# The first expert in two token halves, and three more weight loads ahead of the routing

**Profiler page.** The page is one execution under the profiler, slowest core; times in us unless marked ns, Lnnn a source line. Parts: engine busy times, 40 slices in busy tenths (PEclk is TensorE's granted clock), DMA queues, the critical chain, the costliest instruction groups (busy, mean ns, idle before and its releaser), DMA issues.

```text
span 1270.4 us, 17084 instructions
## 1 busy us (share of the span) xinstructions
PE 1175.4 (93%) x7027; PEld 594.7 (47%) x7027; DVE 289.1 (23%) x613; ACT 167.4 (13%) x360; POOL 134.9 (11%) x200
## 2 busy tenths in 40 slices
PE   8899999999989999899999899999799997999874
PEld 4664777855534444344443344443344442344332
DVE  3750996324210211101011011011002111011102
ACT  2201212202110111011011010011110110110001
POOL 4440787120000000000000000000000000000000
PEclk9999999999998999989999799999899999999886
DMA  9969424843999999999999999999999999999995
GB/s 354 325 237 362 160 87 184 317 168 150 377 412 420 421 420 421 420 421 401 421 421 421 420 421 409 420 421 421 421 411 420 420 420 421 421 415 421 421 420 225
DMA packets 88659, 465.93 MB, mean 367 GB/s; under 512 B 12467, under 2 KB 13624, under 8 KB 39428
## 3 DMA queue, kind: packets, MB, share of 16 engines
q1 hardware_dynamic: 86756, 460.27, 89.3%
q0 software_dynamic: 1568, 4.46, 1.1%
q10 hardware_dynamic: 256, 0.09, 0.0%
HBM read 463.72 MB, written 3.16 MB: 367 GB/s over the span
## 4 chain that ended last, share of the span: by engine, by line
PE 51%; SPq 30%; DMA 14%; issue 2%; DVE 2%; ACT 1%; POOL 1%; DVEq 0%; ACTq 0%; POOLq 0%
SPq L567 30%; DMA ring_w<-in_w_exp_out 10%; PE psum L779 8%; PE psum L1108 7%; PE psum L1211 4%; PE psum L1104 4%; PE psum L794 3%; PE psum L1113 3%; PE psum L727 2%; DMA ring<-in_w_ada 2%; PE psum L1213 2%; PE psum L750 2%; PE psum L1037 2%; PE psum L851 1%; PE psum L1245 1%
## 5 line engine op out<-in xcount | busy, mean ns | idle before, releaser
L1108 PE MATMUL psum<-ring_w,xe 128*64 128x512 f32 x960 | 210.8, 595 | 2.8 <-DMA ring_w<-in_w_exp_in 2.7
L1954 DVE TENSOR_SCALAR row_a<-psum 128x512 f32<-128x512 f32 (+1 forms) x37 | 22.1, 597 | 617.0 <-PE psum L1127 446.7
L1113 PE MATMUL psum<-ring_w,xe 128*32 128x256 f32 x1536 | 108.5, 429 | 40.9 <-DMA ring_w<-in_w_exp_in 37.2
L1108 PEld LDWEIGHTS psum<-ring_w,xe 128*64 128x64 f32 x960 | 66.7, 137 | 138.6 <-issue 127.2
L1213 PE MATMUL psum<-ring_w,aT 128*64 128x512 f32 x480 | 117.0, 611 | 4.5 <-DMA ring_w<-in_w_exp_out 4.2
L1104 PE MATMUL psum<-ring_w,xe 128*128 128x512 f32 x256 | 113.8, 597 | 3.1 <-DMA ring_w<-in_w_exp_in 3.0
L618 POOL TENSOR_SCALAR small<-small 128x1 f32<-128x1 f32 x6 | 1.5, 256 | 973.5 <-ACT row_g L1569 960.6
L1113 PEld LDWEIGHTS psum<-ring_w,xe 128*32 128x32 f32 x1536 | 49.1, 119 | 96.4 <-DMA ring_w<-in_w_exp_in 59.6
L1502 ACT ACTIVATE row_b<-row_a 128x512 f32<-128x512 f32 (+1 forms) x37 | 20.5, 554 | 535.3 <-DVE row_a L1954 535.3
L779 PE MATMUL psum<-hT,ring 128*128 128x256 f32 x384 | 88.0, 384 | 0.0
L779 PEld LDWEIGHTS psum<-hT,ring 128*128 128x128 f32 x384 | 71.7, 190 | 13.6 <-issue 4.6
(11 more groups left out here) (314 smaller groups left out, 1062.1 us busy)
## 6 DMA issues: line engine op xcount, KB each, us to landing
ring_w<-in_w_exp_in SPq DMA_DIRECT2D x256, 1024.0 KB, 26.0
ring_w<-in_w_exp_out SPq DMA_DIRECT2D x128, 1024.0 KB, 26.2
ring<-in_w_ada SPq DMA_DIRECT2D x12, 2048.0 KB, 14.2
ring<-in_w_in SPq DMA_DIRECT2D x7, 2048.0 KB, 12.6
ring<-in_w_out SPq DMA_DIRECT2D x2, 2048.0 KB, 9.6
ring<-in_w_in SPq DMA_DIRECT2D x2, 1024.0 KB, 18.0
ring<-in_w_att_out SPq DMA_DIRECT2D x1, 2048.0 KB, 8.1
ring<-in_w_glu SPq DMA_DIRECT2D x1, 2048.0 KB, 7.7
```

Of the source, the lines that this page charges most:

```text
L1108: mm = pe.matmul(bank[b][64 * n:64 * n + 64, :], rows[:, k, :], w[:, FF * b + 512 * n:FF * b + 512 * n + 512], start=k == 0, stop=False, t ...
L1113: mm = pe.matmul(bank[0][32 * n:32 * n + 32, 256 * b:256 * b + 256], rows[:, k, :], w[:, FF * b + 256 * n:FF * b + 256 * n + 256], start=k ...
```

**Starting point.**

| | before |
|---|---|
| median of 3 runs | 1271.22 us (1268.46 to 1273.89) |
| span of the profiled execution | 1270.4 us |
| PE busy | 1175.4 us (93%), 7027 records |
| DVE, ACT, POOL busy | 289.1, 167.4, 134.9 us |
| read from HBM | 463.72 MB, mean 367 GB/s over the span |
| expert loads, issue to landing | 26.0 us (in), 26.2 us (out), medians |

**Task.**

```python
x = x + gt1 * rms_norm(mixer_out, g_post_mix)
h = rms_norm(x, g_pre_ffn) * (1.0 + sc2) + sh2
logits = h @ w_router + b_router              # 256 x 32
top_val, top_idx = lax.top_k(logits, 4)       # 4 of 32 experts for each token
gates = jax.nn.softmax(top_val, axis=-1)
# for each expert e, on the tokens that chose it:
gu = xb @ w1[e] + b1[e]                       # 1024 -> 2048
g, up = minimum(gu[:, :1024], 7), clip(gu[:, 1024:], -7, 7)
act = (up + 1.0) * g * sigmoid(1.702 * g)
y = act @ w2[e] + b2[e]                       # 1024 -> 1024
out[token] += gate * y
x = x + gt2 * rms_norm(out, g_post_ffn)
```

**Modification.** Place 0 becomes two 64-row parts, one for each token half, both on 64-column tiles. A part takes only the tokens of its half (up to 64; more go the way of the overflow). For expert 0 the reference's routing has 10 and 13 tokens in the halves, and 21 for expert 1. Expert 1 gets a key of its own, so that it is always in place 1, which is now an H: the group "QQHH" is "HQQH". With its number fixed, loads 12, 13 and 14 (place 1 in) go out behind `glu_ready`, in the mixer; the rest of expert 1 doesn't wait for `order_ready`. To make room, `rT` and `y_sb` move to other parts of the work buffer.

On PE, all eight steps of the first half come ahead of all eight of the second, the first six of them woven between the turn, logits, ranks and gather of the second half; the unread matmuls there go. `up_first(a, k)` frees its slot only with a = 1. ACT gets `rows_first`, DVE `first_rows`. The tests for overflow get longer.

```diff
-CAP = {"F": 96, "B": P, "H": P // 2, "Q": P // 4}
+CAP = {"F": P, "B": P, "H": P // 2, "Q": P // 4}
-GATHERS = ["F", "QQHH", "HHH", "QBQ", "HHH", "QBQ", "HHH", "QBQ", "HHH", "QBQ", "HQQ"]
+GATHERS = ["F", "HQQH", "HHH", "QBQ", "HHH", "QBQ", "HHH", "QBQ", "HHH", "QBQ", "HQQ"]
...
-    key = np.where(e == 0, 65536.0, -e)
+    key = np.where(e < 2, 65536.0 / (1 + e), -e)
...
+                if name == "glu":
+                    sp.wait_ge(glu_ready, 1)
+                    for n in range(12, SLOTS):
+                        load(n, second)
+            expert_at = {0: first, 1: second}
+            for n in range(SLOTS, len(LOADS)):
                 p = LOADS[n][0]
-                if p and p not in expert_at:
+                if p not in expert_at:
+                    sp.wait_ge(order_ready, 1)
...
+            def gather_first(a):
+                pe.wait_ge(pick_ready, a + 1)
+                pe.wait_ge(normed, TT + a + 1)
+                for r in range(2):
+                    for k in range(4):
+                        mm = pe.matmul(bank[6 + r][:, UNIT * k:UNIT * k + UNIT], h2[:, a, (4 * r + k) * P:(4 * r + k + 1) * P],
+                                       pick[:, 0, a, 0:UNIT], start=True, stop=True)
+                    mm.then_inc(gathered, 1)
...
+            def up_first(a, k, halves=(0, 1)):
+                pe.wait_ge(xe_in, 2 * a + 1 + k // 4)
+                w, free = arrived(0, "in", k)
+                for b in halves:
+                    for n in range(2):
+                        mm = pe.matmul(bank[2 * a + b][64 * n:64 * n + 64, :], xe[:, 0, k, UNIT * a:UNIT * a + UNIT],
+                                       w[:, FF * b + 512 * n:FF * b + 512 * n + 512], start=k == 0, stop=False,
+                                       tile_position=(0, 64 * n), skip_group_check=True)
+                if a:
+                    mm.then_inc(free, 1)
...
+            tokens("wo1", 1, aoT, between=ranks_of_first_half)
+            gather_first(0)
+            up_first(0, 0)
+            up_first(0, 1, (0,))
+            turn_x1(1)
+            up_first(0, 1, (1,))
+            logits(1)
+            up_first(0, 2)
+            up_first(0, 3)
+            ranks_of_second_half()
+            up_first(0, 4)
+            gather_first(1)
+            up_first(0, 5)
...
+            up_first(0, 6)
+            up_first(0, 7)
+            turn_rows()
+            for k in range(8):
+                up_first(1, k)
+                if k == 2:
+                    by_place()
+                if k == 4:
+                    first_bias(0)
+            first_bias(1)
             pe.wait_ge(order_ready, 2)
             for r in range(len(ROUNDS_AT[0])):
                 gather(next(gathers), bank[4 + r])
-            turn_pick(0, 0)
...
             turn_act(0, 0)
             turn_act(0, 1)
-            turn_pick(0, 1)
+            turn_pick(0)
```

`down_first` has, for each step, the 64-column matmuls of both parts (eight instead of four and eight smaller ones). In `combine(0)` each part adds to the sums of its own token half alone. DVE's `gates(0)` moves behind the copies of the turned x, `gates(1)` behind the ranks' `pos`, and the overflow test behind the copy that gives `order_ready`:

```diff
             largest(0)
-            gates(0)
+            first_rows(0)
             weighed_y(1, 1)
             new_x(1)
...
+            gates(0)
             largest(1)
...
+            first_rows(1)
```

More of the change, by code:

```diff
@@ L77 @@
 XE_W = max(WIDTH)
-BY_SIZE = [p for kind in "FBHQ" for p in range(NE) if KIND[p] == kind]
+BY_SIZE = [0, 1] + [p for kind in "BHQ" for p in range(2, NE) if KIND[p] == kind]
 N_BIG, N_HALF = KIND.count("B"), KIND.count("H")
@@ L572, in _ @@
                 load(n, first)
+            second = slice(1, 2)
             for name, s in (("glu", 1), ("so", 2), ("wo0", 3), ("wo1", 0)):
@@ L783, in features, with tokens @@
                 mm.then_inc(fill_done, 1)
[L785 removed]
+            def tokens(name, a, lhs, merged=False, between=None):
                 s = MIX.index(name) % MIX_SLOTS
@@ L795, in tokens @@
                                    start=k == 0, stop=k == KD - 1)
+                    if k == 4 and between is not None:
+                        between()
                 mm.then_inc(fill_done, 1)
@@ L1012, in _ @@
             logits(0)
-            tokens("wo1", 1, aoT)
-            pe.wait_ge(mask_ready, 1)
-            pe.matmul(bank[3][:, 0:NE], tri, msk[:, 0, :], start=True, stop=True, skip_group_check=True)
-            for v in (slice(NE, 2 * NE), slice(2 * NE, 3 * NE)):
-                pe.matmul(bank[3][:, v], ones, msk[:, 0, :], start=False, stop=False, skip_group_check=True)
-            unread(5, bank[2])
-            turn_x1(1)
-            logits(1)
-            unread(4, bank[2])
-            pe.wait_ge(mask_ready, 2)
@@ new lines, in first_bias @@
+            def first_bias(a):
+                pe.wait_ge(sel_ready, 1)
+                pe.wait_ge(b1_ready, 2)
+                for b in range(2):
+                    mm = pe.matmul(bank[2 * a + b], sel[:, 0, 0:P], b1_hl[:, 512 * b:512 * b + 512], start=False, stop=True,
+                                   skip_group_check=True)
+                mm.then_inc(up_done, 1)
+            tokens("wo1", 1, aoT, between=ranks_of_first_half)
+            gather_first(0)
+            up_first(0, 0)
+            up_first(0, 1, (0,))
@@ L1049, in _ @@
+            turn_x1(1)
[7 more added lines that the diff above has]
+            up_first(0, 5)
             pe.wait_ge(pos_ready, 1)
-            pe.matmul(bank[7][0:1, 2 * NE:3 * NE], cst[0:NE, C_E:C_E + 1], pos[0:NE, :], start=True, stop=True
+            pe.matmul(bank[5][0:1, 0:NE], cst[0:NE, C_E:C_E + 1], pos[0:NE, :], start=True, stop=True
@@ L1051, in _, with turn_rows @@
                       ).then_inc(order_done, 1)
+            def turn_rows():
+                pe.wait_ge(rg_ready, 1)
+                pe.wait_ge(xe_in, 2 * TT)
+                for a in range(TT):
+                    mm = pe.transpose(bank[6][0:2 * NE, a * P:(a + 1) * P], rg[:, a, :], ident)
+                mm.then_inc(rg_turned, 1)
             def by_place():
@@ L1464, in normal_x1, with rows_first @@
                 act.activation(h2[:, a, :], xs[:, a, :], ACT.Copy, scale=rstd[:, a:a + 1]).then_inc(normed, 1)
+            def rows_first(a):
+                for r in range(2):
+                    act.wait_ge(gathered, 2 * a + r + 1)
+                    for k in range(4 * r, 4 * r + 4):
+                        last = act.activation(xe[:, 0, k, UNIT * a:UNIT * a + UNIT],
+                                              bank[6 + r][:, UNIT * (k % 4):UNIT * (k % 4) + UNIT],
+                                              ACT.Identity, bias=x_shift[:, k:k + 1], scale=x_scale[:, k:k + 1])
+                    last.then_inc(xe_in, 1)
             square_y(0, 0)
@@ new lines, in _ @@
+            chain(ts(key_cmp[:, 0:1], rank, N_BIG + N_HALF + 0.5, -64.0 * (CAP["H"] - CAP["Q"]), ALU.is_gt, ALU.mult))
+            V.do(stt(far, row_of[:, :, 0:1], NOWHERE / 2, far, ALU.is_lt, ALU.mult))
+            chain(ts(over, over, key_cmp[:, 0:1], key_cmp[:, 1:2], ALU.add, ALU.add))
+            chain(ts(over, over, key_cmp[:, 2:3], 64.0 * CAP["B"], ALU.add, ALU.add))
+            chain(tt(over, key_col, over, ALU.is_gt))
+            ts(over, over, key_cmp[:, 4:5], key_cmp[:, 5:6], ALU.add, ALU.add).then_inc(over_ready, 1)
@@ L1993, in _ @@
                         q = n * NE + p
+                        if KIND[p] == "F":
+                            for a in range(TT):
+                                if a == n:
+                                    V.do(ts(rowx[:, a, q:q + 1], rowp[:, a, p:p + 1], -float(UNIT), None, ALU.add))
+                                else:
+                                    V.do(dve.memset(rowx[:, a, q:q + 1], -1.0))
+                            continue
                         V.do(ts(rowx[:, :, q:q + 1], rowp[:, :, p:p + 1], -float(shift), None, ALU.add))
```

216 lines of the change are left out of this document (85 added, 131 removed).

**Forecast.** The weight stream, flat out at about 421 GB/s except for holes, was taken to bound the kernel. Terms -2.5 + 3.1 + 1.4 - 0.8 = +1.2 us, added to the median 1271.22, gave 1272.4 us, range 1265 to 1277.5.

**Outcome.** About level: a run takes 0.21% more time than it did.

The changed kernel takes 1272.66 us (median of 20 runs, 1268.28 to 1278.81), the kernel before, run beside it, 1270.55 (20 runs, 1266.73 to 1275.56). The ratio is 1.0021, with 1.0011 to 1.0031 as its 95% interval: the change costs 2.7 us, between 1.4 and 3.9. That is a small loss, and a sure one. The forecast was 1272.4, with 1.2 us of it for the change.

What follows compares the result with a forecast made beforehand.

Steps and rivals of the forecast that it cites:

- the case it took as likeliest: Whole kernel: the forecast itself holds, 1272.4 us, within 1270 to 1275; chance 0.40.
- early loads: In the mixer: loads 12 to 14 fit into free transfer room, cost nothing and bring no gain by themselves.
- term 1: Ahead of up(1, 0): load 23 goes out at 343.1 against 345.63, so the stream resumes earlier; -2.5 us.
- term 4: At the first 128-row expert: PE arrives about 5 us ahead, shortening the stream's gap to perhaps half; -0.8 us.
- Term 2: Behind load 23: added PE work gives load 43 its slot at 396.1, where 393.0 was needed; +3.1 us.
- rival D: Ahead of up(2, 0): the clock falls in the 2 us wait, ten microseconds at half clock; 1278 us, chance 0.12.
- rival B: In begin_sums: full clock, as waits alone don't lower it; -2.5 - 0.8, 1267.9 us, chance 0.27.
- Term 3: Behind load 43: the next five slots come in 11.4 us where the stream wants 10; +1.4 us.
- third hole: At the first 128-row expert: 408 GB/s from 550 to 600 before the change, 1.5 us of stream lost.
- C: At loads 23 and 43: both slots come in time, no hole at all; 1264.5 to 1265.4 us, chance 0.10.
- E: In the first expert's halves: waits for DVE or ACT delay the first free slot 3 us; 1275.4 us, chance 0.11.

Runs made afterwards that it cites:

- the first experiment: Kernel before with only the three early loads and what they need, expert 1 fixed in its 32-row place: 1271.49 us, ratio 1.0009.
- the second: Changed kernel with loads 12 to 14 sent only when the order is known: 1271.12 us, ratio 1.0009.
- the last: Changed kernel with rank 1 in a 32-row place, begin_sums moved early and loads 12 to 14 sent with the order: 1266.48 us, ratio 0.9974.
- the delay of 3.6 us: Changed kernel with rank 1 in a 32-row place, plus four unread matmuls ahead of the gathers of up(1, 0): 1270.55 us, ratio 1.0001.
- both cures: Changed kernel with rank 1 in a 32-row place and begin_sums moved ahead of up(2, 0): 1266.48 us, ratio 0.9971.
- the small place: Changed kernel with rank 1 in a 32-row place again, place 3 taking the 64 rows back: 1267.06 us, ratio 0.9979.

**Why the prediction came out as it did.**

The forecast of 1272.4 lies 0.3 us from the median, and the case it took as likeliest is the one that happened: a gain at load 23 and a larger loss at load 43. But in the unit that matters, the change against before, it said +1.2 and the runs say +2.7 (1.4 to 3.9). The median of before had moved too, from 1271.22 to 1270.55. Part of the agreement is therefore luck. The terms:

| step | predicted | measured |
|---|---|---|
| early loads: cost at the second reading of x | 0 | 0 (new_x(0) at 281.58, the 1.27 later of everything) |
| first slot freed, from the tokens step | +32.15 | +32.5 |
| up(1, 0) starts, X | +52.75 | +53.21 |
| load 23 goes out | +54.65 | +55.32 |
| term 1, against before | -2.5 | -1.9 |
| up(2, 0) starts | X + 18.2 | X + 17.95 |
| up(2, 0) with its bias | 7.7 | 9.39 |
| begin_sums | 6.94 | 5.51 |
| load 43 goes out | X + 54.9 | X + 55.15 |
| terms 2 and 3 | +4.5 | +4.9 |
| term 4 | -0.8 | 0 |
| sum | +1.2 | +3.0 |

**The early loads.** Right. The window from 250 to 281 rose from 228 to 347 GB/s and new_x(0) on DVE was not late by it. That they bring nothing by themselves was said, and the first experiment showed it; the second and the last showed that they bring nothing with the halves either.

**Term 1.** The mechanism was right, and the delay of 3.6 us showed a slope of about one. The size was 0.6 short. The path to X took 0.46 us more than counted: the PE rows between the ranks and the gathers come to what was added up, step by step within a few tenths, each with a little more at a change of shape. The other 0.2 is between the end of up(1, 0)'s first step and the issue: X + 2.11 measured, X + 1.85 taken. The prediction put the issue at the end of the step. Before, it came 1.26 behind the start (344.37 to 345.63), where a step takes 0.9: some 0.3 between the two belonged in the sum.

**Term 2.** Load 43 was 3.0 us late, 3.1 were predicted. The total was right by luck: two of its parts were wrong, in opposite directions. begin_sums had 5.51 us and not 6.94, since the clock fell in the middle of it and not at its start (1.00 from 385 to 388.5, 0.51 behind). And up(2, 0) was 1.7 longer, since the clock was at 0.54 from 361.2 to 364.6, right behind the wait of 2.15 us. That is rival D's mechanism, at a third of the length given for it: 3.4 us of low clock and not ten. Rival D as told, 1278, did not happen. Nor is it a fixed cost: three other kernels had the same wait (2.15 or 2.16), and their up(2, 0) took 7.11. What rival B read from 352 to 355, that waits alone don't lower the clock, held before and in those three, and in the profile of the changed kernel it is in doubt.

**Term 3.** +1.4 was predicted; what is left of the 4.9 beside load 43's own lateness is 1.9. PE's steps make 1.1 of it: load 47 went out 11.1 us behind load 43 (409.21 - 398.09), where the stream wants 10 and the prediction had 11.4. The other 0.8 is stream that ran below 421 GB/s in each stretch up to 415 (352 still from 410 to 415), with few loads queued; why it did, these traces don't resolve.

**Term 4.** Wrong, and the largest miss of the four. In the stretch around the first 128-row expert, wide enough to hold the whole hole in both, the first row of before and the second of the changed kernel have the same rate:

```profile
550.00:620.00 70.00, 67.58 (x385) 32.77 (x382) 9.20 (x22) 8.31 (x18) 0.00 (x0) 1.00 1.00 412
```

```profile
550.00:620.00 70.00, 66.96 (x391) 32.72 (x390) 10.81 (x26) 8.85 (x19) 0.00 (x0) 1.00 1.00 412
```

It was argued that PE would reach that expert with a lead of about 5 us. The four numbers in that bracket add up to 5.9, not 5, and combine(0), 4.80 before and 3.4 after, is -1.4 and not -2.4. But no lead can be kept in a kernel that waits for its stream. PE's timeline ahead of the expert, before and after:

```profile
540.55 1.94 PE L1113 MATMUL psum<-ring_w,xe 128*32 128x256 f32 x16 [1.41 <-DMA ring_w<-in_w_exp_in]
```

```profile
540.34 1.07 PE L1157 MATMUL psum<-ring_w,xe 128*32 128x256 f32 x16 [1.42 <-DMA ring_w<-in_w_exp_in]
```

In both kernels the steps there already wait for their loads, so PE starts the expert as late as the stream lets it, whatever it gained before: at 560.02 before and at 563.98 in the changed kernel, 2.7 us later counted from the tokens step. I had read how large the third hole was and not whether PE was waiting ahead of it. This is 0.8 of the 1.8 us between +1.2 and +3.0; term 1 is 0.6 of it, and terms 2 and 3 are 0.4. The sum also leaves the later 128-row experts and the tail as they were; in this pair of profiles they moved by 1.3 and -1.1 us, at places where the clock differed.

**The rivals.** B needed full clock in begin_sums; with work in the waits, or begin_sums moved, it came about: the hole went, as B's working has it, and the times (1269.25 and 1268.90) lie 1.0 to 1.4 above its 1267.9, which has the too large terms 1 and 4 in it. C (no hole at all) wasn't reached by any version with the early loads; without them and with both cures the first hole was 0.4 us and the second none, and the kernel took 1266.48, not 1264.5. E fell: the longest wait of PE between the tokens step and the gathers was 0.49 us.

**What to carry to other kernels.**

In a kernel that is bound by a stream through a ring of buffers, ask of each change which load is the first to wait for a slot, and what work stands before that slot: loads fetched ahead of it only move the idle time. Then ask the same for each later load that has a deadline: here 1.9 us won at one slot became 4.9 us lost at the next, because the same change made the work between them heavier. In these runs a low clock or a wait cost time only where such a deadline was missed, so find the deadline first and then choose the cheapest of the cures; two cures of one deadline did not add up here.

**What the runs showed of the hardware.**

- Waits of 1.19 and 0.47 us with 32-row matmuls behind them brought TensorE to 1.2 GHz (0.51) for 6.6 us in the changed kernel, and the work there grew in every kernel that has it: begin_sums 5.1 to 6.9 us instead of 3.7, combine(0) 3.5 to 3.8 instead of 2.0 (before, its waits were 0.99 and 0.47). Two matmuls of 2.15 us in all, put into the waits, kept it at 2.4 GHz (1.00 from 352 to 395).
- The same wait of 2.15 us ahead of up(2, 0) was followed by 1.2 GHz in the changed kernel (8.80 us) and not in three others (7.11). Behind begin_sums, moved early and with only 0.48 us of wait ahead, the clock fell in all three kernels that have it (0.52 from 359.3 to 362.7 in the first of them). One profile can't tell what a given wait will do to the clock.
- A change between whole-array matmuls and 64-column tiles costs 0.12 us on a step of eight records (1.86 for 1.74), and 0.16 on a gather round of eight (1.50 for 1.34).
- In 12 us of the mixer that no change touched, the clock was 0.57, 0.86 or 1.00 from profile to profile, and the last tokens step came at 284.2 to 289.9 us. A single profile of each kernel would have given +4.2 us for a change that costs 2.7, and the one of the small place, with clock 1.00 in those 12 us, ran 1262.75 against its own median of 1267.06.
